# Attention scores of the second block as three fp32r products of split queries and keys

## The edit

Queries and keys of the mixers are kept as hi and lo (fp32r). ScalarE writes the hi part from the bank; VectorE then subtracts it from the same bank to make the lo part, and only that frees the bank. A pair's scores are three passes of fp32r per map. For A and B the scores of the 16 meta keys of both maps come from one product of all 128 partitions with 32 columns per pass, against keys laid out block by block with zeros elsewhere (near_hi, near_lo); a wait inside the pair (meta_scored) is gone. The tensors of the other stages that were named qbuf and kbuf lie in the same place as q_hi and k_hi.

```diff
@@ -462,6 +462,8 @@
 META_TURNED = {e: x for x, e in enumerate(e for e in ORDER if e[0] == "vturn" or
                                           e[0] == "turn" and (e[1] < 16 or e[1] % 2 == 0))}
 TURN_LIST = list(TURNED)
+KEY_ITEMS = [j for j, x in enumerate(ITEMS) if x[0] in ("k", "kv")]
+QUERY_ITEMS = [j for j, x in enumerate(ITEMS) if x[0] == "q"]
 
 
 def meta_event(v):
@@ -553,7 +555,8 @@
         e = items(len(ITEMS[0::2]), len(ITEMS[1::2]))
         count = {name: sum(x[0] == name for x in ORDER) for name in ("pair", "turn", "value", "vturn", "oturn")}
         gates, branches = (sum(x[0] == kind for x in ITEMS) for kind in ("gate", "branch"))
-        e.update(s_full=count["pair"], meta_scored=32, scored=UNITS, negm=UNITS, probs=UNITS, lam_step=16, mixed=32,
+        e.update(s_full=count["pair"], key_hi=len(KEY_ITEMS),
+                 query_hi=len(QUERY_ITEMS), scored=UNITS, negm=UNITS, probs=UNITS, lam_step=16, mixed=32,
                  pt_full=len(TURNED), pt_a=len(TURNED), meta_full=len(META_TURNED),
                  meta_out=len(META_TURNED), o_low=4, o_full=48, rinv=16 + 64, o_out=48, o_hi=32, normal=64,
                  sink_exp=32, sink_sum=32, squares_in=4, o_root=4, o_rstd=4, o_scaled=4, gate_ready=gates,
@@ -664,8 +667,13 @@
         raw = [sb(f"raw{s}", [P, HALF, P]) for s in range(2)]
         w_hi = [sb(f"w_hi{s}", [P, HALF, P], F32R) for s in range(2)]
         w_lo = [sb(f"w_lo{s}", [P, HALF, P], F32R) for s in range(2)]
-        qbuf = sb("qbuf", [P, 2, T])
-        kbuf = sb("kbuf", [P, 2, T])
+        with ExitStack() as plain:
+            qbuf, kbuf = (plain.enter_context(nc.sbuf_tensor(name, [P, 2, T], F32)) for name in ("qbuf", "kbuf"))
+        q_hi, k_hi = (sb(name, [P, 2, T], F32R) for name in ("q_hi", "k_hi"))
+        q_lo = sb("q_lo", [P, 2, T], F32R)
+        k_lo = sb("k_lo", [P, 2, T], F32R)
+        near_hi = sb("near_hi", [P, 2, 2 * META], F32R)
+        near_lo = sb("near_lo", [P, 2, 2 * META], F32R)
         vT = sb("vT", [P, T])
         v_tok = sb("v_tok", [P, 5, P])
         probs = sb("probs", [P, 2, T])
@@ -756,6 +764,7 @@
         sco = ctx.enter_context(nc.psum_tensor("sco", [P, 4, 512], F32))
         turned_of = [acc[:, 2, :], sco[:, 3, :]]
         meta_turned = sco[0:META, 1, 32:32 + 2 * P]
+        meta_scores = sco[:, 1, :].rearrange("p (a b) -> p a b", b=META)[:, 0:SEQ // META:SEQ // META - 1, :]
         score_of = [sco[:, 0:2, :].rearrange("p a b -> p (a b)")[:, 0:T],
                     sco[:, 1:3, :].rearrange("p a b -> p (a b)")[:, SEQ - META:2 * SEQ]]
 
@@ -1489,27 +1498,29 @@
                         pe.wait_ge(S["root_ready"], n.at("root_ready", 0))
                     if t == 1:
 
-                        for kind in ("kv" if name == "C2" else "k", "q"):
-                            j = ITEMS.index((kind, name, i // 2 * 2 if kind == "kv" else i, KT))
+                        keys = ITEMS.index(("kv", name, i // 2 * 2, KT) if name == "C2" else ("k", name, i, KT))
+                        for j in (keys, ITEMS.index(("q", name, i, KT))):
                             pe.wait_ge(S[f"acc_free{j % 2}"], n.at(f"acc_free{j % 2}", k_of_item(j)))
                     pe.wait_ge(S["scored"], n.at("scored", 2 * pair))
+                    at, queries = keys_at(name, i), slice(TILES[t][0], TILES[t][0] + P)
                     if name == "C2":
 
                         seen = seen_tiles(t)
                         size = P * len(seen)
                         parts = ([(0, 0, META + size)] if seen[0] == 1 else
                                  [(META, TILES[seen[0]][0], size), (0, 0, META)])
-                        parts = [(hh, 2 * hh, to, c, keys) for to, c, keys in parts for hh in range(2)]
                     else:
-                        parts = [(0, 1, 0, 0, META), (0, 0, 0, META, SEQ), (1, 2, 0, META, SEQ), (1, 1, SEQ - META, 0, META)]
-                    for x, (hh, bank, to, c, size) in enumerate(parts):
-                        r = slice(64 * hh, 64 * hh + 64)
-                        if name != "C2" and x == 3:
-                            pe.wait_ge(S["meta_scored"], n.at("meta_scored", pair + 1))
-                        mm = pe.matmul(sco[:, bank, to:to + size], qbuf[r, i % 2, TILES[t][0]:TILES[t][0] + P],
-                                       kbuf[r, keys_at(name, i), c:c + size], start=True, stop=True)
-                        if name != "C2" and x == 0:
-                            mm.then_inc(S["meta_scored"], 1)
+                        parts = [(0, META, SEQ)]
+                        for q, near in ((q_hi, near_hi), (q_hi, near_lo), (q_lo, near_hi)):
+                            pe.matmul(meta_scores, q[:, i % 2, queries],
+                                      near[:, at, :].rearrange("p (a b) -> p a b", a=2),
+                                      start=near is near_hi and q is q_hi, stop=q is q_lo)
+                    for to, c, size in parts:
+                        for q, k in ((q_hi, k_hi), (q_hi, k_lo), (q_lo, k_hi)):
+                            for hh in range(2):
+                                r = slice(64 * hh, 64 * hh + 64)
+                                mm = pe.matmul(sco[:, 2 * hh, to:to + size], q[r, i % 2, queries], k[r, at, c:c + size],
+                                               start=k is k_hi and q is q_hi, stop=q is q_lo)
                     mm.then_inc(S["s_full"], 1)
 
                 def bank_free(x):
@@ -1957,16 +1968,21 @@
                     if kind != "branch":
                         act.wait_ge(S[f"item_done{slot}"], n.at(f"item_done{slot}", k))
                     if kind == "k":
-                        act.activation(span(kbuf[:, at % 2, :], 2), banks(acc, 0, 2), ACT.Copy).then_inc(free, 1)
+                        act.activation(span(k_hi[:, at % 2, :], 2), banks(acc, 0, 2), ACT.Copy)
+                        for hh in range(2):
+                            r, own = slice(64 * hh, 64 * hh + 64), slice(META * hh, META * hh + META)
+                            last = act.activation(near_hi[r, at % 2, own], acc[r, 0, 0:META], ACT.Copy)
+                        last.then_inc(S["key_hi"], 1)
                     elif kind == "v":
                         act.activation(span(vT[:, :], 2), banks(acc, 0, 2), ACT.Copy).then_inc(free, 1)
                     elif kind == "q":
-                        act.activation(qbuf[:, at % 2, META:T], acc[:, slot, :], ACT.Copy).then_inc(free, 1)
+                        act.activation(q_hi[:, at % 2, META:T], acc[:, slot, :], ACT.Copy).then_inc(S["query_hi"], 1)
                     elif kind == "kv":
                         for half in range(2):
-                            act.activation(span(kbuf[64 * half:64 * half + 64, at // 2, :], 2),
+                            act.activation(span(k_hi[64 * half:64 * half + 64, at // 2, :], 2),
                                            banks(acc, 0, 2, slice(0, 64)), ACT.Copy)
-                        act.activation(span(vT[0:64, :], 2), banks(acc, 0, 2, slice(64, P)), ACT.Copy).then_inc(free, 1)
+                        act.activation(span(vT[0:64, :], 2), banks(acc, 0, 2, slice(64, P)), ACT.Copy).then_inc(
+                            S["key_hi"], 1)
                     elif kind == "gate":
                         if name == "B2":
                             act.wait_ge(S["y_done"], n.at("y_done", at + 1))
@@ -2556,7 +2572,27 @@
 
                     kind, name, at, tiles = ITEMS[j]
                     slot, k = j % 2, k_of_item(j)
-                    if kind == "branch":
+                    if kind == "q":
+                        dve.wait_ge(S["query_hi"], n.at("query_hi", QUERY_ITEMS.index(j) + 1))
+                        dve.tensor_tensor(q_lo[:, at % 2, META:T], acc[:, slot, :], q_hi[:, at % 2, META:T].bitcast(F32),
+                                          ALU.subtract).then_inc(S[f"acc_free{slot}"], 1)
+                    elif kind in ("k", "kv"):
+                        s = keys_at(name, at)
+                        dve.wait_ge(S["key_hi"], n.at("key_hi", KEY_ITEMS.index(j) + 1))
+                        if kind == "k":
+                            for hh in range(2):
+                                r, own = slice(64 * hh, 64 * hh + 64), slice(META * hh, META * hh + META)
+                                dve.tensor_tensor(near_lo[r, s, own], acc[r, 0, 0:META], near_hi[r, s, own].bitcast(F32),
+                                                  ALU.subtract)
+                            last = dve.tensor_tensor(span(k_lo[:, s, :], 2), banks(acc, 0, 2),
+                                                     span(k_hi[:, s, :].bitcast(F32), 2), ALU.subtract)
+                        else:
+                            for half in range(2):
+                                last = dve.tensor_tensor(span(k_lo[64 * half:64 * half + 64, s, :], 2),
+                                                         banks(acc, 0, 2, slice(0, 64)),
```

(10 more changed lines are left out.)

## The computation

```python
# A: per head two maps (m), all keys seen
s = jnp.einsum("bqhmd,bkhmd->bhmqk", qb, k).astype(jnp.float32) * scale
# B: neighbours on the grid (kernel: all keys and a mask), and the meta keys
s = jnp.einsum("bchd,bxyhd->bhcxy", q_row, k_nb).astype(jnp.float32) * scale
sm = jnp.einsum("bchd,bmhd->bhcm", q_row, km).astype(jnp.float32) * scale
# C: four query heads to one key head, keys at most 128 places away, and the meta keys
s_b = jnp.einsum("bqkgd,bjkd->bkgqj", qb, kb).astype(jnp.float32) * scale + band_bias
s_m = jnp.einsum("bqkgd,bmkd->bkgqm", qb, km).astype(jnp.float32) * scale
```

## Baseline

| what | before |
|---|---|
| time, median of three runs | 2276.01 us |
| span of the profiled execution | 2277.5 us |
| granted TensorE clock, mean | 0.995 |
| PE busy in the whole span | 2219.2 us (97%) |
| DVE / ACT busy in the whole span | 1243.9 us (55%) / 903.5 us (40%) |
| stage 1272 to 1812 us: PE / DVE / ACT busy | 510.7 / 277.5 / 237.2 us of 540 |
| PE share of the chain that ended last | 64%, and 19% "issue" |
| share of that chain on L1509 (mixer scores) | 2% |

### Profiler output for the unedited kernel

The page is one execution under the profiler, slowest core; times in us unless marked ns, Lnnn a source line. Parts: engine busy times, 40 slices in busy tenths (PEclk is TensorE's granted clock), DMA queues, the critical chain, the costliest instruction groups (busy, mean ns, idle before and its releaser), DMA issues.

```text
span 2277.5 us, 36049 instructions
## 1 busy us (share of the span) xinstructions
PE 2219.2 (97%) x12592; PEld 1820.2 (80%) x12592; DVE 1243.9 (55%) x2668; ACT 903.5 (40%) x1815; POOL 220.5 (10%) x201
## 2 busy tenths in 40 slices
PE   8999999999999999999999899999999999999998
PEld 6567766778888889999999777777777787888887
DVE  5779786467736745533442545544555655443442
ACT  5455445444414443322322444444444433322332
POOL 0100043310000031000001000111100130000001
PEclk9999999999999999999999999999999999999999
DMA  4111211235533342342233222243333233332332
GB/s 119 36 37 37 65 47 52 79 102 150 157 102 95 113 129 78 91 129 88 85 106 99 57 85 81 74 111 94 98 92 98 81 97 89 95 108 77 97 105 75
DMA packets 400393, 205.67 MB, mean 90 GB/s; under 512 B 68956, under 2 KB 393928, under 8 KB 400284
## 3 DMA queue, kind: packets, MB, share of 16 engines
q1 hardware_dynamic: 399365, 203.83, 31.3%
q10 hardware_dynamic: 919, 0.43, 0.1%
HBM read 201.94 MB, written 14.80 MB: 95 GB/s over the span
## 4 chain that ended last, share of the span: by engine, by line
PE 64%; issue 19%; DVE 4%; ACT 2%; POOL 1%; POOLq 0%; DVEq 0%; ACTq 0%
PE acc L1169 34%; PE acc L1474 16%; PE acc L1220 5%; PE sco L1509 2%; PE acc L1573 1%; PE acc L1569 1%; DVE w_lo L2272 1%; PE sco L1262 1%; PE sco L1549 1%; POOL vT L1095 1%; PE acc L1309 1%; PE acc L1549 0%; PE sco L1529 0%; PE acc L1296 0%; DVE bias L2260 0%
## 5 line engine op out<-in xcount | busy, mean ns | idle before, releaser
L1710 ACT ACTIVATE w_hi<-raw 128x512 fp32r<-128x512 f32 (+4 forms) x656 | 372.0, 614 | 694.4 <-PE acc L1169 661.2
L2272 DVE TENSOR_TENSOR w_lo<-raw,w_hi 128x512 fp32r<-128x512 f32 (+4 forms) x656 | 423.2, 685 | 143.8 <-ACT w_hi L1710 139.5
L1169 PE MATMUL acc<-xn_hi,w_hi 128*128 128x512 f32 (+1 forms) x1408 | 421.1, 340 | 2.1 <-DVE qbuf L2826 2.1
L1169 PE MATMUL acc<-xn_lo,w_hi 128*128 128x512 f32 (+1 forms) x1408 | 422.1, 340 | 0.0
L1169 PE MATMUL acc<-xn_hi,w_lo 128*128 128x512 f32 (+1 forms) x1408 | 420.3, 339 | 0.0
L1169 PEld LDWEIGHTS acc<-xn_hi,w_hi 128*128 128x128 f32 x1408 | 241.9, 188 | 35.8 <-DVE qbuf L2826 3.0
L1169 PEld LDWEIGHTS acc<-xn_lo,w_hi 128*128 128x128 f32 x1408 | 241.2, 188 | 31.2 <-issue 0.5
L1169 PEld LDWEIGHTS acc<-xn_hi,w_lo 128*128 128x128 f32 x1408 | 241.5, 188 | 30.0
L1169 PE MATMUL acc<-hid_lo,w_hi 128*128 128x512 f32 (+1 forms) x832 | 261.5, 349 | 0.0
L1169 PE MATMUL acc<-hid_hi,w_lo 128*128 128x512 f32 (+1 forms) x832 | 260.6, 348 | 0.0
L1169 PE MATMUL acc<-hid_hi,w_hi 128*128 128x512 f32 (+1 forms) x832 | 259.8, 347 | 0.8 <-DVE hid_lo L2768 0.8
(11 more groups left out here) (397 smaller groups left out, 3065.7 us busy)
## 6 DMA issues: line engine op xcount, KB each, us to landing
raw<-in_w_ffn_in SPq DMA_DIRECT2D x176, 256.0 KB, 3.0
raw<-in_w_in SPq DMA_DIRECT2D x118, 256.0 KB, 3.2
raw<-in_w_up SPq DMA_DIRECT2D x88, 256.0 KB, 3.0
raw<-in_w_ffn_out SPq DMA_DIRECT2D x32, 384.0 KB, 3.3
raw<-in_w_gate SPq DMA_DIRECT2D x48, 256.0 KB, 3.0
raw<-in_w_ffn_out SPq DMA_DIRECT2D x32, 320.0 KB, 3.7
raw<-in_w_out SPq DMA_DIRECT2D x32, 256.0 KB, 2.8
bias<-grids_dram SPq DMA_DIRECT2D x64, 128.0 KB, 2.9
```

The lines of the kernel that those rows point to most:

```text
L1169: mm = pe.matmul(acc[0:m, 2 * slot + b, 0:size], w[slot][:, t, 0:m], x[:, place(t), c:c + size], start=(t == 0 and w is w_hi and x is xh), ...
L1710: act.activation(w_hi[slot][:, a:b, :], raw[slot][:, a:b, :], ACT.Copy).then_inc(S[f"hi_ready{slot}"], parts)
L2272: dve.tensor_tensor(w_lo[slot][:, a:b, :], raw[slot][:, a:b, :], w_hi[slot][:, a:b, :].bitcast(F32), ALU.subtract).then_inc(S[f"split{slot ...
```

## Expected

TensorE was taken to bound the mixers' stage, through its time in pairs and its waits for banks. Shorter pairs (-11 us) and later banks (+13.5 us) summed to +2.5 us: 2278.5 us, between 2267 and 2291.

## Measured

Run time went up by 1.2%.

The changed kernel takes 2305.06 us (median of 4 runs, 2298.0 to 2310.75) against 2276.43 us of the kernel before (4 runs, 2275.7 to 2278.1): the ratio is 1.0121, 95% interval 1.0104 to 1.0138. It is slower by 28.6 us, outside the range that was given (2267 to 2291 us).

What follows compares the result with a forecast made beforehand.

Steps and rivals of the forecast that it cites:

- Banks free later cost 13.5 us: Mixers' stage: TensorE waits longer for banks, 12 us behind k and kv items and 1.5 us for the first two q items.
- The added VectorE work is hidden where it has slack: Mixers' stage: about 20 us of added VectorE work was to be hidden in that engine's slack.
- Shorter pairs give 11 us: Mixers' stage: A and B pairs go from 1.48 to about 1.15 us, saving 10 us over 32; C's pairs gain 1.
- the clear loss to 2300 us: Mixers' score pairs: if the fp32r maps don't overlap, a pair takes about 1.85 us and 32 cost 12 us, ending at 2300.

## Looking back

### Why the prediction was wrong

The prediction was 2278.5 us, between 2267 and 2291, almost no change: 13.5 us lost to banks freed later, 11 us gained by shorter pairs. It failed by leaving out the clock: TensorE's idle gaps were priced by their length alone. The main cause of the loss is that the accumulation banks of the key items are freed later, by VectorE's subtraction instead of ScalarE's copy, and that this costs twice: TensorE stands still, and its clock is halved after the gap. With the key banks alone freed by the copy again, and all added instructions kept, the kernel took 2283.03 us against 2277.67 of the kernel before, instead of 2305.06.

- "Banks free later cost 13.5 us" was about right as far as it went. Behind the eight k items TensorE waited 10.8 us more (9.6 had been summed), behind the two kv items 2.9 (2.6), and in front of the first pairs 1.4 (1.5). Together these are 15.1 us. The trace has 19.8 us more idle time in the stage; the other 4.7 us are 3.3 in front of the transposes of the output rows and 1.4 in front of items that need a q item's bank.
- "The added VectorE work is hidden where it has slack" failed in front of the transposes of the output rows. Three heads' q items end just ahead of them, and VectorE's subtraction for the queries (q_lo, 0.69 us) is queued in front of the scaling they wait for. With all banks freed early and VectorE not waiting for ScalarE, the kernel still took 2281.36 us against 2276.68, and TensorE's wait in front of these transposes was 8.7 us against 5.5. At one of them the chain that ends in the scaling was 1.07 us longer, of which 0.60 is that subtraction and 0.46 lies on ScalarE, where two small copies of the keys were added.
- The clock was not in the sum at all, and this is its largest error. Gaps were priced by their length. But the stage of the changed kernel has 34.1 us at 1.2 GHz against 3.4 us before, and TensorE's products then start 0.43 us apart instead of 0.23; that took 14.3 us more (half of the half-speed time in which TensorE had work). With ten products whose results nobody uses in each of thirteen gaps (and the banks as late as ever) the half-speed time fell back to 3.4 us and the kernel took 2295.06 us, 10 us less than without them. The Trainium skill, page "TensorE: Matmul & The Clock Gate", section "What's actually happening", says that the throttled state is the default and that activity releases it; that rule was not drawn on, and the trace agrees as far as it shows: behind a stretch of 3.40 us with 1.13 us of work the granted clock was 0.50, and behind one with 3.24 us of work it was 1.00 again.
- "Shorter pairs give 11 us" had the mechanism right and the size wrong. The fp32r products of the two maps do overlap, so the clear loss to 2300 us that had been named for the case that they don't (itself outside the stated range) did not come about; the measured loss has another cause. But a pair's place went from 1.48 to 1.35 us, not to 1.15: the three small meta products take 0.33 us, and the first pass after them 0.34 instead of 0.23. By the sums of the stages the gain is 5 us or a little more in all (4.9 to 5.6). Part of it is in the products: 56.0 us for all pairs before, 53.7 us with all banks freed early, where the clock disturbs little. The rest is ahead of them: over the 46 pairs that no idle time precedes, the first score product starts on average 0.30 us after the product ahead of it in before and 0.24 us with all banks freed early, which makes 2.8 us. At one place it is 0.33 us in before (1350.14 to 1350.47 us) and 0.23 us in the changed kernel (1351.56 to 1351.79).
- The sum by the traces is +19.8 (idle) + 14.3 (clock) - 5.6 (pairs) = +28.5 us for the stage. The sum put on record was +2.5 us; the 26 us between the two are 14.3 of the clock, 6.3 of idle time and 5.4 of the pairs. With 19.8 and -5.6 alone it would have been 14 us, 0.6%: slower, but within the range.
- The spread of the changed kernel's times goes with the clock too. Its four runs had mean granted clocks of 0.994, 0.990, 0.988 and 0.987 at spans of 2295.8, 2301.3, 2304.5 and 2308.6 us; taking (1 - clock) x span away leaves 2277 to 2282 us, 5 us apart instead of 13.

### What to carry to other kernels

When the result of an accumulation bank has to be split, whatever frees the bank should be one short copy; a second engine that reads the bank after the first puts its own time, its queue and a handover into the wait of the next product. Where TensorE is the bound, price a new gap not by its length alone: look at the gaps that are there, and ask whether a longer one will be followed by products at half speed, and whether independent work can be moved into it. And small work added to an engine "with slack" has to be placed in its queue: find what stands right behind it and who waits for that.

### What the runs showed of the hardware

- TensorE's clock fell behind gaps of 1.6 to 2.9 us between products. In the changed kernel seven of the eight gaps of 2.1 to 2.9 us were followed by 3.4 us at 1.2 GHz (6.8 us once), and two of the nine of 1.4 to 2.0 us. It differed between kernels for the same gap: with the scores back in plain fp32 and the banks still late, one of 2.44 us at 1405.24 was followed by none, and one of 2.43 us at 1397.63 in the changed kernel was. The changed kernel has a spread of 13 us in four runs; the kernel before had 2.4 us in the four beside them and 6.9 in another twelve (2273.38 to 2280.24).
- Adding 130 unused products of 256 columns to TensorE, the engine that bounds the kernel, made the changed kernel 10 us faster (2305.06 to 2295.06 us).
- Two ScalarE copies of 64x16 take 0.35 us together where one of 128x528 takes 0.59, and two VectorE subtractions of 64x16 take 0.36 where one of 128x528 takes 0.71. In a chain that somebody waits for, such small pieces count.
